# RWKV key-query products: by direction with the two heads alternating, or one run for each head

## The edit

The products are issued direction by direction. Within a direction each product of a pair is issued for the even head and then for the odd head; all waits of the two groups stand ahead of the direction's first product. The products themselves, their PSUM places and the masks are the same.

```diff
--- before.py
+++ after.py
@@ -1807,28 +1807,23 @@
                 s = i * 2 + c
                 inp, v, sm = IN[c], V[c], SM[c]
                 pe.wait_ge(loaded[c], i * 96 + 96)
-                for g, (d, par) in enumerate(groups):
-                    o, base = 64 * par, 2048 * par
-                    if g < 2:
-                        if not first:
-
-                            if g == 0:
-                                pe.wait_ge(t_cp, s)
-                            else:
-                                pe.wait_ge(y_cp, s)
-                                pe.wait_ge(s_ad, s * 2)
-                    else:
-                        pe.wait_ge(a_cp, s * 4 + (g - 1))
+                for d in range(2):
+                    if d:
+                        pe.wait_ge(a_cp, s * 4 + 2)
+                    elif not first:
+                        pe.wait_ge(t_cp, s)
+                        pe.wait_ge(y_cp, s)
+                        pe.wait_ge(s_ad, s * 2)
                     for p in range(CT):
-                        k, b, a = (inp[o:o + 64, d, p, w, :] for w in (0, 2, 3))
-                        kr = inp[o:o + 64, d, p, 0:2, :].rearrange("p w n -> p (w n)")
-                        nc.tensor.matmul(F[:, base + 256 * p:base + 256 * (p + 1)], lhsT=b, rhs=kr,
-                                         start=True, stop=True)
-                        at = base + 768 + 256 * p
-                        nc.tensor.matmul(F[:, at:at + 256], lhsT=a, rhs=kr, start=True, stop=True)
-                        at = base + 1536 + P * p
-                        last = nc.tensor.matmul(F[:, at:at + P], lhsT=k, rhs=b, start=True, stop=True)
-                    last.then_inc(a_mm, 1)
+                        for w, moving, first_col, width, step in ((2, 0, 0, 2, 256), (3, 0, 768, 2, 256),
+                                                                  (0, 2, 1536, 1, P)):
+                            for par in range(2):
+                                o, at = 64 * par, 2048 * par + first_col + step * p
+                                rhs = inp[o:o + 64, d, p, moving:moving + width, :].rearrange("p w n -> p (w n)")
+                                last = nc.tensor.matmul(F[:, at:at + step], lhsT=inp[o:o + 64, d, p, w, :],
+                                                        rhs=rhs, start=True, stop=True)
+                                if p == CT - 1 and w == 0:
+                                    last.then_inc(a_mm, 1)
                 pe.wait_ge(a_cp, s * 4 + 4)
                 for n, b in enumerate(JOINS):
                     for g, (d, par) in enumerate(groups):
```

## The program it belongs to

```python
def wkv7_scan(r, w, k, v, kk, a, reverse):
    def step(state, inp):
        r_t, w_t, k_t, v_t, kk_t, a_t = inp
        sa = jnp.einsum('bhij,bhj->bhi', state, -kk_t)
        state = (state * w_t[..., None, :]
                 + sa[..., :, None] * (kk_t * a_t)[..., None, :]
                 + v_t[..., :, None] * k_t[..., None, :])
        y_t = jnp.einsum('bhij,bhj->bhi', state, r_t)
        return state, y_t
    ...
    _, ys = lax.scan(step, state0, (r, w, k, v, kk, a), reverse=reverse)
    return ys

for d, (wd, ad) in enumerate(((wdf, adf), (wdb, adb))):
    ...
    ys = wkv7_scan(r_tm, tm(heads(w)), tm(k_d), v_tm, kk_tm, tm(heads(a)), reverse=(d == 1))
    outs.append(jnp.moveaxis(ys, 0, 1))
y = outs[0] + outs[1]
```

## Baseline

| what | value |
|---|---|
| median of 3 runs | 4616.49 us |
| span of the profiled execution | 4615.8 us |
| TensorE matmuls busy | 4158.0 us (90%), 18102 instructions |
| VectorE busy | 1747.4 us (38%) |
| mean granted TensorE clock | 0.943 |
| RWKV steps, first product to last output | about 2898 to 3593 us, a step about 87 us |
| granted clock, 3330 to 3348 us (products of one step) | 1.00 |
| granted clock, 2898 to 2916 us (first step) | 0.50 |
| granted clock, 3419 to 3444 us (products of another step) | 0.52 |
| granted clock, first 18 us of the steps at 2985, 3072, 3159, 3247 and 3510 | 1.00, 0.97, 0.93, 0.85, 0.94 |
| L1825 matmuls (64 partitions x 256), 192 | min 375, median 378, max 794 ns |

### One profiled run, no edit

The page is one execution under the profiler, slowest core; times in us unless marked ns, Lnnn a source line. Parts: engine busy times, 40 slices in busy tenths (PEclk is TensorE's granted clock), DMA queues, the critical chain, the costliest instruction groups (busy, mean ns, idle before and its releaser), DMA issues. The chain is left out here.

```text
span 4615.8 us, 42973 instructions
## 1 busy us (share of the span) xinstructions
PE 4158.0 (90%) x18102; PEld 2708.4 (59%) x18102; DVE 1747.4 (38%) x2281; ACT 724.2 (16%) x870; POOL 161.8 (4%) x144
## 2 busy tenths in 40 slices
PE   7999999999999999989979953899999874999996
PEld 3444478545777777768844431899889452444442
DVE  2111200103677667760023948566556224000001
ACT  2000000102333333330020043000000110000001
POOL 0000000000000000000000002111111000000000
PEclk9999999999999999999989975899989977999998
DMA  3010011100000000001120114100100142878776
GB/s 121 28 46 37 32 69 37 73 32 28 28 28 27 27 27 27 32 19 55 37 87 37 47 41 123 62 18 18 35 18 1 64 187 87 318 300 328 300 305 223
DMA packets 83350, 393.06 MB, mean 85 GB/s; under 512 B 17936, under 2 KB 45840, under 8 KB 64528
## 3 DMA queue, kind: packets, MB, share of 16 engines
q1 hardware_dynamic: 78608, 374.30, 21.2%
q0 software_dynamic: 4608, 16.78, 1.4%
HBM read 344.40 MB, written 46.66 MB: 85 GB/s over the span
## 5 line engine op out<-in xcount | busy, mean ns | idle before, releaser
L684 PE MATMUL ps<-sb_ht,sb_ring 128*128 128x512 f32 x2176 | 942.6, 594 | 10.6 <-PEq L149 8.1
L684 PEld LDWEIGHTS ps<-sb_ht,sb_ring 128*128 128x128 f32 x2176 | 412.9, 191 | 526.2 <-issue 526.2
L497 PE MATMUL ps<-sb_ring,sb_zt 128*128 128x256 f32 x2048 | 448.4, 382 | 11.6 <-PEq L149 9.7
L380 PE MATMUL ps<-sb_ht,sb_ring 128*128 128x512 f32 x1024 | 442.8, 595 | 3.3 <-PEq L149 2.1
L2250 PE MATMUL ps<-sb_zt,sb_scr 128*128 128x512 f32 x1024 | 444.1, 595 | 1.1 <-ACT sb_scr L2314 1.1
L497 PEld LDWEIGHTS ps<-sb_ring,sb_zt 128*128 128x128 f32 x2048 | 392.4, 192 | 68.9 <-issue 15.9
L380 PEld LDWEIGHTS ps<-sb_ht,sb_ring 128*128 128x128 f32 x1024 | 195.0, 191 | 250.2 <-issue 250.2
L2250 PEld LDWEIGHTS ps<-sb_zt,sb_scr 128*128 128x128 f32 x1024 | 195.5, 191 | 246.5 <-issue 245.1
L511 DVE TENSOR_TENSOR sb_scr<-ps,sb_scr 128x256 f32<-128x256 f32 (+1 forms) x80 | 38.2, 478 | 530.2 <-PE ps L497 485.9
L2250 PE MATMUL ps<-sb_ring,sb_scr 128*128 128x512 f32 x512 | 227.0, 597 | 10.3 <-DMA sb_ring<-in_expert_gate 5.3
L785 PEld LDWEIGHTS ps<-sb_ring,sb_ht 128*128 128x128 f32 x2048 | 231.2, 192 | 7.6 <-issue 7.6
(11 more groups left out here) (327 smaller groups left out, 4503.0 us busy)
## 6 DMA issues: line engine op xcount, KB each, us to landing
sb_ring<-in_expert_gate SPq DMA_DIRECT2D x32, 2048.0 KB, 14.5
sb_zt<-in_expert_up SPq DMA_DIRECT2D x32, 2048.0 KB, 17.8
sb_zt<-in_expert_down SPq DMA_DIRECT2D x32, 2048.0 KB, 7.8
sb_ring<-in_hgrn_heads SPq DMA_DIRECT2D x16, 1536.0 KB, 6.3
sb_ring<-in_pool_in SPq DMA_DIRECT2D x8, 2048.0 KB, 8.7
sb_zt<-rwkv_operands SPq DMA_DIRECT2D x16, 768.0 KB, 5.0
sb_ring<-in_mix_in SPq DMA_DIRECT2D x5, 2048.0 KB, 7.7
sb_scr<-in_x SPq DMA_DIRECT2D x16, 512.0 KB, 7.0
```

The costliest lines, as they stand in the source:

```text
L380: last = nc.tensor.matmul(M.ps[:, unit % 4, half * 512:(half + 1) * 512], lhsT=w[:, k, m * P:(m + 1) * P], rhs=M.ht[:, k, half * 512:(half ...
L497: last = nc.tensor.matmul(bank(M, u % 8)[:, 0:cols], lhsT=zt[:, k, t * P:(t + 1) * P], rhs=w[:, k, :], start=k == 0, stop=k == kt - 1)
L684: last = nc.tensor.matmul(M.ps[:, unit, half * 512:(half + 1) * 512], lhsT=w[:, k, cols], rhs=M.ht[:, k, half * 512:(half + 1) * 512], sta ...
```

## On the chip

The edit cost 0.79% of the run time.

The changed kernel takes 4655.17 us (median of 4 runs, 4653.81 to 4661.03) where the kernel before takes 4618.65 us (4 runs): a ratio of 1.0079, 95% interval 1.0065 to 1.0093. It is slower by 36.5 us.

What follows compares the result with a forecast made beforehand. The serial chain of products, VectorE masks and joins was taken to bound each step: 4.3 us later, 26 us over six steps, about zero in half-clock steps, plus 10 us for the clock, gave 4652 us, 8 in 10 between 4626 and 4692.

Steps and rivals of the forecast that it cites:

- The order of the work: In a recurrence step, late products and masks taking turns start the joins 4.3 us later; 26 us over six full-clock steps.
- The overlap of the two heads: In a direction's key-query products, alternating heads overlap on different partitions: 3.4 us, where two heads took close to 6.5.
- I add an estimated 10 us for a lower clock over all steps.: TensorE idles more, twice 4.6 us and 3.5 us at a step's start; the lower clock adds 10 us in all.
- The steps at half clock: First step and the one at 3419: a direction costs 6.5 us where two heads cost near 11; about zero net.
- The rest of the step: From the joins on: no change was counted, as the joins already begin slow behind an idle 2.46 us.
- The rival without overlap: Alternation in one in-order queue gives no overlap: each direction costs 3.1 us more, near 4690 us; no separate chance given.
- The strongest way to the other side: Full overlap, most steps near half clock anyway, shorter products outweighing waits by 2 us a step: about 4602 us; faster 0.07.

## Review

### Why the prediction came out where it did

The measured time, 36.5 us more, lies within 1 us of the forecast 35.5, but that closeness is luck: one term was 13 us too small, and two that were put at nothing gave back 15 us. The main cause of the slowdown is shown: with all waits ahead of a direction, TensorE's products and VectorE's masks take turns instead of running side by side, and each turn is an idle time of TensorE, in which or behind which its clock falls to half. In six of the eight steps the way from the first addition to the state to the first join, called the front here, grew from 15.6 to 23.9 us: 4.4 us by the turns and 3.9 us by the clock.

- *The order of the work.* The prediction replayed one step: products start 3.5 us later than the even head's did, no mask runs beside a product, a direction with the heads alternating takes the time of one head. That gave a front of 19.8 us where the kernel before has 15.5. It holds. With TensorE kept busy during the waits, by products that nobody reads, the front was 19.8 to 20.0 us in five of seven steps, and the kernel took 1.0040 times the time before. In the six steps whose products ran at a clock of 1.00 before (the lower values in the table of granted clocks there come from windows that reach beyond the products) this term is (20.0 - 15.6) x 6 = 26.4 us, as forecast.
- *The overlap of the two heads.* Forecast from one border between heads, where two products began 0.01 us apart. It holds: a direction of 36 matmuls took 3.5 us at full clock, as long as one head alone, and 5.2 and 5.7 us in the changed kernel; before the change two heads in turn took half of 13.1 us at the same full clock. With both heads reading the same rows, in the same order, a direction took 12.8 and 13.2 us at a clock of 0.50 to 0.52, and the kernel 1.0327 times the time before; even half of that is 6.4 and 6.6 us.
- *"I add an estimated 10 us for a lower clock over all steps."* This step failed. The clock was at 0.50 for some 3.4 us of the first direction and 4.4 us of the second, with the waits of 3.8 and 4.7 us ahead of them, which made the directions 5.2 and 5.7 us instead of 3.5. The front is 23.9 us where it is 20.0 at a held clock: 3.9 us a step, 23.3 us in six steps, where the estimate was 10. That the idle time causes it is shown by the kernel kept busy, whose same products had a clock of 1.00. The Trainium skill, page "TensorE: Matmul & The Clock Gate", section "HAM oscillation — how this bites in real kernels", describes the same pattern, with waits for transfers: a wait between short stretches of matmuls throttles TensorE again, and the next stretch starts at the low clock, each time. The trace agrees, with 0.50 in each direction and at the start of the joins.
- *The steps at half clock, forecast at about zero.* They gave back 7.7 us: the first step was 6.0 us shorter and the one at 3418 us 1.7 us (93.82 to 92.16). There two heads took 10.6 us before, near the 11 of the forecast, but both together took 5.2 to 5.7 us after and not 6.5, as the clock came back within the direction. So the saving outweighs the waits; all steps after are alike at 92.2 us, while before they ranged from 83.5 to 93.8 us.
- *The rest of the step, forecast as unchanged.* From the first join to the next addition a step took 68.3 us after and, in those six steps, 69.5 us before: 7.5 us returned. A stretch at half clock lies at the start of the joins in both kernels. It ended some 7.5 us behind their start in a step before (at 3347.8) and 4.5 us behind it in a step after (at 3376.3). That this difference is the whole 1.2 us a step is not shown. TensorE's windows, the step before first:

```profile
3348.80:3355.00 6.20, 5.36 (x26) 0.50 0.00 0
3355.00:3356.00 1.00, 1.00 (x9) 0.84 0.00 0
```

```profile
3376.30:3380.30 4.00, 4.00 (x19) 0.50 0.00 0
3380.00:3381.00 1.00, 1.00 (x9) 0.69 0.00 0
```

Together, from the means of the six steps: 26.4 + 23.3 - 7.7 - 7.5 = 34.5 us, against 34.6 us measured over the recurrence. (The parts are read from the same traces as the total, so this shows that none is missing and not that each has the cause named.)

The rival without overlap was priced at 3.1 us a direction and 4690 us. Its price was far too low: the kernel with the same waits and a run for each head took 4715.98 us (ratio 1.0226), and the one with both heads on the same rows 4764.27 us, because the clock stayed at 0.50 through nearly all of their products. So the alternation by itself is worth 1.5% to a kernel with these waits (ratio 1.0226 without it, 1.0079 with it), and the waits cost more than it returns. The strongest way to the other side, most steps near half clock already before, did not occur: besides the first step one of the other seven was.

With the alternation in direction 1 alone, direction 0 keeping its early start, the kernel took 1.0040 times the time before: about half of the loss belongs to each direction. What was not tried is the alternation with a finer hand-over to VectorE, so nothing is said of its time.

### What to carry to other kernels

Before interleaving two streams of small products, write down which consumer ran beside which of them: a faster producer that hands over everything at once can leave the two engines taking turns. Price each wait that this opens twice, once for its length and once for TensorE's clock behind it, with the durations of a stretch at the lower clock. Steps that ran at different clocks before must be summed apart, since the same change gained 6.0 us in one and lost 8.7 us in another.

### What the runs showed of the hardware

The clock did not come back in the same way for all busy stretches. Behind a wait of 3.8 us, 36 matmuls that alternate between partitions 0 to 63 and 64 to 127 had it from 0.50 back at 0.93 in the fifth microsecond. The same number, TensorE just as busy, on one half at a time took 11 to 13 us in two kernels (one with a run for each head, one with all on the lower half), and the clock, once at 0.50, stayed there to the end of the direction; it was at 1.00 within some 7 us once the joins, on 128 partitions, ran. Yet a clock that was at 1.00 was held through 12 to 13 us of products on one half at a time in six steps of the kernel before. What in the array decides this the runs don't tell.

Matmuls on different rows overtake each other. In the timeline of the kernel before, at the border between the odd head of direction 0 and the even head of direction 1, the even head's first product (L1825, two instructions) stands in the program behind the odd head's last one (L1830), and starts ahead of it, at 3338.64 and 3338.96:

```profile
3338.85 0.38 PE L1828 MATMUL ps<-sb_zt 64*128 64x256 f32 x1
3338.96 0.38 PE L1825 MATMUL ps<-sb_zt 64*128 64x256 f32 x1
3339.06 0.38 PE L1830 MATMUL ps<-sb_zt 64*128 64x128 f32 x2
```

The Trainium skill, page "TensorE: Matmul & The Clock Gate", section "The mechanism", states that matmuls start and end strictly in program order. This trace differs, by 0.4 us of starts; its ends are modelled, so it says nothing of the ends.
